# A Strassen form of the second feed-forward products in a two-layer kernel

**Trace summary.** The page is one execution under the profiler, slowest core; times in us unless marked ns, Lnnn a source line. Parts: engine busy times, 40 slices in busy tenths (PEclk is TensorE's granted clock), DMA queues, the critical chain, the costliest instruction groups (busy, mean ns, idle before and its releaser), DMA issues.

```text
span 1541.8 us, 17750 instructions
## 1 busy us (share of the span) xinstructions
PE 1477.3 (96%) x7194; PEld 1181.4 (77%) x7194; DVE 702.8 (46%) x1145; ACT 623.6 (40%) x1186; POOL 134.9 (9%) x74
## 2 busy tenths in 40 slices
PE   6999999999999999999999997999889999999998
PEld 5877777656677788888888886877568888888886
DVE  5445443546533663323232344587544533334343
ACT  7333332566433563221313244455754433133222
POOL 0101111110001201010101000010000001000100
PEclk9999999999999999999999998999989999999999
DMA  6332222111122523232323212231112324233321
GB/s 216 102 96 68 69 110 96 35 48 42 55 80 73 204 83 121 96 96 72 124 78 111 99 37 83 91 110 60 41 30 77 114 68 123 63 101 109 93 71 55
DMA packets 38273, 135.01 MB, mean 88 GB/s; under 512 B 4896, under 2 KB 5280, under 8 KB 37936
## 3 DMA queue, kind: packets, MB, share of 16 engines
q1 hardware_dynamic: 38192, 133.88, 26.5%
HBM read 131.76 MB, written 2.10 MB: 87 GB/s over the span
## 4 chain that ended last, share of the span: by engine, by line
PE 86%; DVE 6%; ACT 5%; issue 1%; DMA 1%; SPq 0%; POOL 0%; DVEq 0%; ACTq 0%
PE bank L1213 13%; PE bank L1214 12%; PE bank L1215 12%; PE bank L1265 9%; PE bank L1266 9%; PE bank L1267 9%; PE bank L1246 3%; PE bank L1248 3%; PE bank L1247 3%; PE bank L1454 1%; DVE w_lo L2021 1%; PE bank L1480 1%; PE bank L1232 1%; PE bank L1234 1%; PE bank L1233 1%
## 5 line engine op out<-in xcount | busy, mean ns | idle before, releaser
L1213 PE MATMUL bank<-h_hi,w_hi 128*128 128x512 f32 x848 | 334.1, 394 | 0.8 <-DVE cat L2478 0.7
L1214 PE MATMUL bank<-h_hi,w_lo 128*128 128x512 f32 x848 | 331.2, 391 | 0.0
L1215 PE MATMUL bank<-h_lo,w_hi 128*128 128x512 f32 x848 | 330.9, 390 | 0.0
L1575 ACT ACTIVATE w_hi<-w_raw 128x1024 fp32r<-128x1024 f32 (+2 forms) x227 | 229.8, 1033 | 248.9 <-PE bank L1267 192.6
L2021 DVE TENSOR_TENSOR w_lo<-w_raw,w_hi 128x1024 fp32r<-128x1024 f32 (+1 forms) x182 | 228.3, 1266 | 182.0 <-ACT w_hi L1575 181.8
L2520 POOL TENSOR_TENSOR w_lo<-w_raw,w_hi 128x1024 fp32r<-128x1024 f32 (+2 forms) x45 | 107.7, 2393 | 1075.5 <-ACT w_hi L1575 1075.5
L1213 PEld LDWEIGHTS bank<-h_hi,w_hi 128*128 128x128 f32 x848 | 159.8, 188 | 38.9 <-issue 5.4
L1215 PEld LDWEIGHTS bank<-h_lo,w_hi 128*128 128x128 f32 x848 | 159.8, 188 | 33.6
L1214 PEld LDWEIGHTS bank<-h_hi,w_lo 128*128 128x128 f32 x848 | 159.9, 189 | 32.3
L1265 PE MATMUL bank<-w_hi,f_hi 128*128 128x512 f32 x432 | 168.2, 389 | 0.0
L1267 PE MATMUL bank<-w_lo,f_hi 128*128 128x512 f32 x432 | 168.1, 389 | 0.0
(11 more groups left out here) (256 smaller groups left out, 2026.7 us busy)
## 6 DMA issues: line engine op xcount, KB each, us to landing
w_raw<-in_wstream SPq DMA_DIRECT2D x224, 512.0 KB, 3.3
x<-in_x SPq DMA_DIRECT2D x8, 512.0 KB, 6.1
w_k<-in_w_k SPq DMA_DIRECT2D x1, 2048.0 KB, 8.2
w_v<-in_w_v SPq DMA_DIRECT2D x1, 2048.0 KB, 8.9
w_raw<-in_wstream SPq DMA_DIRECT2D x8, 256.0 KB, 2.8
out<-acc SPq DMA_DIRECT2D x8, 256.0 KB, 2.0
w_raw<-in_wstream SPq DMA_DIRECT2D x2, 444.0 KB, 4.3
con<-in_constants SPq DMA_DIRECT2D x1, 712.0 KB, 10.0
```

Of the source, the lines that this page charges most:

```text
L1213: self.nc.tensor.matmul(o, hi[:, j, cols], in_hi[:, j, :], start=(j == 0), stop=False)
L1214: self.nc.tensor.matmul(o, lo[:, j, cols], in_hi[:, j, :], start=False, stop=False)
L1215: done = self.nc.tensor.matmul(o, hi[:, j, cols], in_lo[:, j, :], start=False, stop=(j == nk - 1))
L1575: return self.nc.scalar.activation(out, in_, function, **how)
```

**Starting point.**

| what | value |
|---|---|
| median of 3 runs | 1543.75 us (1542.49 to 1543.95) |
| profiled execution, its own time | 1543.56 us |
| its span in the profile | 1541.8 us |
| busy: PE, DVE, ACT, POOL | 1477.3, 702.8, 623.6, 134.9 us |
| granted TensorE clock, mean | 0.988 of full speed |
| chain of waits that ended last | PE 86%, DVE 6%, ACT 5%, issue 1%, DMA 1% |

**Task.**

```python
# first block (D_FF = 2816)
f = (jax.nn.silu(h @ w_ffn_gate[l]) * (h @ w_ffn_up[l])) @ w_ffn_down[l]
x = x + rms_norm(f, norm_ffn_post[l])
# second block (D_FF_2 = 4096)
h2 = _rmsnorm(x, g_ffn)
x = x + jnp.square(jax.nn.relu(h2 @ w_ff1)) @ w_ff2
# then
return _rmsnorm(x, g_final)
```

**Patch.** For 16 of the 22 inner tiles of the first part and 28 of the 32 of the second, four inner tiles at a time, the down product is made by the Strassen-Winograd scheme: the token rows, the inner tiles and the output columns are each halved, and seven products of half blocks, each of two inner tiles, take the place of eight. A group has 7 x 2 output tiles of 6 matmuls each, 84 in all, where four inner tiles took 96. Sums that the scheme needs are made in these places: of f, four of 128x256 for every two inner tiles by VectorE, with seven half tiles to split in place of four; of the weights, eight of 128x512 for each group by GpSimd, in place in the raw buffers, with seven chunks of 128x1024 to split in place of four; of the products, in the PSUM bank: a product is added behind the last one in the same bank, after VectorE has read it, and VectorE reads all 14. The rest (6 and 4 inner tiles) is made as before. In the second part every other chunk of the up weights goes to GpSimd. Each down weight load now brings both column halves of an inner tile, a fourth raw buffer is added, and the groups in which up products and down products alternate are of four. `nc.tensor.matmul(out, a, b)` is a^T b; `PRODUCTS` has the weight part, the part of f, the bank, the output block and the sign.

```diff
@@ -77,8 +77,27 @@
-FFN1_GROUPS = groups_of(D_FF // P, [6, 6, 4, 6])
-FFN2_GROUPS = groups_of(D_FF2 // P, [6, 6, 5, 5, 5, 5])
...
+SEVEN = {1: 4, 2: 7}
+LAST = {1: D_FF // P - 4 * SEVEN[1], 2: D_FF2 // P - 4 * SEVEN[2]}
...
+PRODUCTS = [("b11", 0, "u", (0, 0), 1), ("t1", 3, "l", (1, 1), 1), ("t2", 5, "u", (0, 1), -1),
+            ("b22", 6, "l", (0, 1), 1), ("t3", 4, "u", (1, 1), -1), ("b21", 1, "c", (0, 0), 1),
+            ("t4", 2, "u", (1, 0), 1)]
+PARTS = {"b11": (0, 0), "b22": (1, 1), "t1": (0, 0), "t3": (0, 1), "t2": (1, 1), "b21": (1, 0), "t4": (1, 0)}
+SUMS = ["t1", "t3", "t2", "t4"]
@@ -94,6 +113,10 @@
+    def by_seven(layer, w, t0):
+        for part in PARTS:
+            out[layer].append((layer, part, (w, t0), 2, cols(0, 512)))
@@ -496,7 +571,25 @@
-    def by_row(self, layer, evacuate, nk, src="h", halves=(0, 1), tile_by_tile=False, tag=(), late=(), begun=0):
+    def by_seven(self, layer, g):
+        held = {part: self.next_chunk(f"down {layer}") for part in PARTS}
+        bank_of = {}
+        for q, (part, _, bank, (row, n), _) in enumerate(PRODUCTS):
+            for p in range(2):
+                t = self.t
+                self.t += 1
+                self.part_tile(t, ("part_out", layer, g, q, p), held[part], bank_of.get((bank, p)))
+                bank_of[bank, p] = t
+                to = layer, 2 * row + p, n
+                self.part_out(layer, q, p, t, self.written.get(to))
+                self.written[to] = t
+                if p == 1:
+                    self.freed[held[part]] = t
+                self.bring(PACE)
@@ -763,38 +857,41 @@
+    def up1(self, first, end):
+        for j in range(max(2 * first, AHEAD), 2 * end):
+            finish(self.by_column("up 1", self.up_out if j % 2 else self.gate_out, 1, f0=j // 2))
+    def up2(self, first, end):
+        for f in range(max(first, AHEAD), end):
+            finish(self.by_column("up 2", self.ff_out, 1, f0=f))
+    def ffn(self, layer, up, down_out):
         if layer == 1:
             first = [(self.up_out if j % 2 else self.gate_out, j // 2) for j in range(AHEAD)]
         else:
             first = [(self.ff_out, f) for f in range(AHEAD)]
         finish(self.first_halves(f"up {layer}", 2 * layer - 1, first))
         self.second_halves(2 * layer - 1)
-        for g in range(len(groups) + 1):
-            if g < len(groups):
-                finish(up(g, *groups[g]))
-            else:
-                self.last_up = self.t
-                self.exp_ln_tables()
-            if g:
-                t0, nt = groups[g - 1]
-                last = g == len(groups)
-                rows = self.by_row(f"down {layer}", down_out, nt, src=("f", layer, t0, g - 1), tile_by_tile=last,
-                                   tag=(g - 1,), late=(2, 3) if last and layer == 1 else ())
-                for n, _ in enumerate(rows):
-                    if last and layer == 1 and n in (5, 6):
-                        self.turn(2, n - 5)
+        up(0, 4)
+        for g in range(1, SEVEN[layer]):
+            up(4 * g, 4 * g + 2)
+            self.by_seven(layer, g - 1)
+            up(4 * g + 2, 4 * g + 4)
+        t0, nt = 4 * SEVEN[layer], LAST[layer]
+        up(t0, t0 + 3)
+        self.by_seven(layer, SEVEN[layer] - 1)
+        self.late_gain(layer)
+        up(t0 + 3, t0 + nt)
+        self.last_up = self.t
+        self.exp_ln_tables()
+        rows = self.by_row(f"down {layer}", down_out, nt, src=("f", layer), tile_by_tile=True,
+                           late=(2, 3) if layer == 1 else (), begun=2 if layer == 1 else 4, once=True)
+        for n, _ in enumerate(rows):
+            if layer == 1 and n in (5, 6):
+                self.turn(2, n - 5)
     def stick(self, u):
@@ -1022,7 +1166,8 @@
-ON_POOL = [n % 5 == 4 for n in range(len(CHUNKS))]
+ON_POOL = [c[1] == "b21" if c[1] in PARTS else n % 2 == 1 if c[0] == "up 2" else n % 5 == 4
+           for n, c in enumerate(CHUNKS)]
@@ -1262,11 +1418,39 @@
             done.then_inc(self.k.sem["lin_done"], 1)
+    def part_tile(self, t, key, n, behind):
+        k = self.k
+        _, layer, g, q, p = key
+        part = PRODUCTS[q][1]
+        hi, lo = (a.rearrange("p (k c) -> p k c", k=2) for a in k.halves_of(n))
+        if behind is None:
+            o = self.take_linear(t)
+        else:
+            self.wait_ge("lin_dve", k.dve_count[behind])
+            b = k.core_bank["tile", t] = k.core_bank["tile", behind]
+            self.ends[b] = [("lin_dve", k.dve_count[t])]
+            o = k.banks[b]
+        rows = slice(P * p, P * p + P)
+        for j in range(2):
+            pair = 2 * g + j
+            self.wait_ge("f_lo_made", f_count(layer, 2 * pair + 1))
+            self.chunk_ready(n)
+            in_hi, in_lo = (a[:, pair % 3, part, rows] for a in (k.f_hi, k.f_lo))
+            self.nc.tensor.matmul(o[:, :], in_hi, hi[:, j, :], start=(behind is None and j == 0), stop=False,
+                                  skip_group_check=True)
+            self.nc.tensor.matmul(o[:, :], in_lo, hi[:, j, :], start=False, stop=False, skip_group_check=True)
+            done = self.nc.tensor.matmul(o[:, :], in_hi, lo[:, j, :], start=False, stop=(j == 1),
+                                         skip_group_check=True)
+        done.then_inc(k.sem["lin_done"], 1)
@@ -1601,9 +1785,17 @@
-        self.wait_ge(f"raw_load{n % NRAW}", 16 * (n // NRAW + 1))
+        if CHUNKS[n][1] in SUMS:
+            self.wait_ge("w_sum", sum_count(n))
+        else:
+            self.loaded(n)
         if free is not None:
             self.wait_ge("lin_done", free + 1)
+        if CHUNKS[n][1] in PARTS:
+            for j, raw in enumerate(k.raw_parts(n)):
+                done = self.act(k.halves_of(n)[0][:, HALVES[j]], raw, ACT.Copy)
+            done.then_inc(k.sem["w_hi"], 1)
+            return
         if n in GUESTS:
             if GUESTS[n][0] == "up 1":
@@ -1752,45 +1944,67 @@
-    def f_high(self, f, g, groups, down):
-        k = self.k
-        at = f - groups[g][0] - (D_FF // P if down == "down2_out" else 0)
-        if g > 1:
-            self.wait_ge("lin_done", self.tile(down, g - 2, 1, TT - 1) + 1)
-        self.act(k.f_hi[:, g % 2, at, :], k.ft[:, f % 2, :], ACT.Copy).then_inc(k.sem["f_hi_made"], 1)
+    def ft_free(self, layer, f):
+        if f < 2:
+            if layer == 1:
+                return
+            layer, f = 1, D_FF // P + f
+        f -= 2
+        if in_pair(layer, f) and f % 2 == 0:
+            self.wait_ge("f_comb", 4 * f_pair(layer, f) + 3)
+        else:
+            self.wait_ge("f_lo_made", f_count(layer, f) - (1 if in_pair(layer, f) else 0))
+    def f_high(self, layer, f):
+        k = self.k
+        t = k.ft[:, f % 2, :]
+        if not in_pair(layer, f):
+            m = f - 4 * SEVEN[layer]
+            if m >= 3:
+                self.wait_ge("lin_done", self.tile("part_out", layer, SEVEN[layer] - 1, len(PRODUCTS) - 1, 1) + 1)
+            self.act(k.f_tile(layer, m)[0], t, ACT.Copy).then_inc(k.sem["f_hi_made"], 1)
+            return
+        pair = f // 2
+        hi = k.f_hi[:, pair % 3, :, :]
+        if pair >= 3:
+            self.wait_ge("lin_done", self.tile("part_out", layer, (pair - 3) // 2, len(PRODUCTS) - 1, 1) + 1)
+        if f % 2 == 0:
+            self.act(hi[:, 0, :], t[:, 0:S // 2], ACT.Copy).then_inc(k.sem["f_hi_made"], 1)
+        else:
+            self.act(hi[:, 1:3, :].rearrange("p a c -> p (a c)"), t, ACT.Copy).then_inc(k.sem["f_hi_made"], 1)
+            self.wait_ge("f_comb", 4 * f_pair(layer, f) + 4)
+            self.act(hi[:, 3:7, :].rearrange("p a c -> p (a c)"), k.f_sum[:, :], ACT.Copy).then_inc(
+                k.sem["f_hi_made"], 1)
     def up_out(self, f, t):
-        g = group_of(FFN1_GROUPS, f)
@@ -2031,8 +2245,12 @@
         if not ON_POOL[n]:
             hi, lo = (half[:, 0:size] for half in k.halves_of(n))
             self.wait_ge("w_hi", n + 1)
-            self.tt(lo, k.w_raw[:, n % NRAW, 0:size], hi.bitcast(F32),
-                    ALU.subtract).then_inc(k.sem["w_lo_dve"], 1)
+            if CHUNKS[n][1] in PARTS:
+                for half, raw in zip(HALVES, k.raw_parts(n)):
+                    done = self.tt(lo[:, half], raw, hi[:, half].bitcast(F32), ALU.subtract)
+            else:
+                done = self.tt(lo, k.raw(RAW_OF[n][0])[:, 0:size], hi.bitcast(F32), ALU.subtract)
+            done.then_inc(k.sem["w_lo_dve"], 1)
@@ -2203,52 +2421,82 @@
         self.wait_ge("lin_dve", k.dve_count[t])
         self.tt(m, m, g, ALU.add).then_inc(k.sem["mixed"], 1)
-    def f_low(self, f, g, t0):
-        k = self.k
-        hi = k.f_hi[:, g % 2, f - t0, :]
-        self.wait_ge("f_hi_made", f + 1)
-        self.tt(k.f_lo[:, g % 2, f - t0, :], k.ft[:, f % 2, :], hi.bitcast(F32), ALU.subtract).then_inc(
-            k.sem["f_lo_made"], 1)
+    def f_low(self, layer, f):
+        k = self.k
+        t = k.ft[:, f % 2, :]
+        made, low = f_count(layer, f), k.sem["f_lo_made"]
+        if not in_pair(layer, f):
```

(142 more changed lines are left out.)

179 lines of the change are left out of this document (93 added, 86 removed).

**Predicted.** TensorE was taken to bound both feed-forward parts, so removed matmuls are removed time: 1543.75 us less 29.7 us for 132 matmuls plus 11 us of stalls gives about 1525 us, range 1512 to 1547 us.

**Outcome.** The edit cost 4.2% of the run time.

The kernel became slower: 1607.76 us (median of 4 runs, 1606.31 to 1611.02) against 1543.85 us measured beside it, a ratio of 1.0418 with a 95% interval of 1.0398 to 1.0438. The profiled execution has a span of 1606.6 us where it was 1541.8 us, 64.8 us more, and a mean granted clock of 0.971 where it was 0.988.

The account below looks back on a forecast made before the run.

Parts of the forecast that it names:

- All of the 29.7 us lies on the path: Both feed-forward parts' down products: 132 fewer matmuls at 225 ns save 29.7 us, since TensorE never idles there.
- 1 us of stall on a group, 11 us: Seven products of each of 11 groups: TensorE stalls 1 us a group, 11 us in all.
- but not locally: Within the 19 us of seven products, VectorE has some 17 us of drains and splits, entered about 5 us late.
- The slack: Seven products: a product adding to a bank waits for its drain with four tiles (5.4 us) between.
- Little for waits on GpSimd's sums: Groups' weight sums on GpSimd: waiting for them was given little time, with no separate figure.
- GpSimd's own room: Per group GpSimd makes eight half-chunk sums and one or more splits, about 12 to 17 us, which fits on average.
- The way to slower: Seven products: VectorE, behind splits awaiting GpSimd's sums, costs TensorE 3.5 us or more a group, 38 us; 1552 us; slower 0.17.
- VectorE's load: Second part's groups: with squares and up chunks VectorE comes to some 30 us of 40.5 us, fitting on average.

**Why the prediction was wrong.**

**Main cause.** In the second feed-forward part TensorE waited for VectorE's drains of product banks, because the preparation of the next group's weights (late loads, GpSimd's sums, splits stretched by them) stood in VectorE's queue in front of the drains. TensorE waited 66.1 us there and another 26.7 us went to matmuls that followed more slowly, 22.2 of it at half clock, against 18.9 us saved. With two of the parts waiting only for the loads that they read, the loads of the parts in raw buffers of their own, and the sums cut to a sixteenth of their width (the rest left unsummed), the second part took 344.7 us in place of 418.9. That gives back 74 of the 97 us that were lost against 321.6 us (the 340.5 us of before less the matmuls saved).

**"All of the 29.7 us lies on the path."** The prediction priced 132 matmuls at 225 ns, all on TensorE's path. Right where nothing else holds TensorE. With the seven products in the first part alone, and plain ones in the second, the kernel took 1529.35 us. Of the 13.6 us gained by the start of the second part, 5.9 us are there already at the first f tile of the first part (583.1 us before, 577.2 us after). Up to there TensorE was spared a wait of 2.6 us for a split in the merge gates. The new choice of a slot, the one freed first, lies on that path, but it was not tried alone. The other 7.7 us answer to 48 matmuls of 0.225 us, 10.8 us, less 3.9 us of waits, to within a microsecond.

**"1 us of stall on a group, 11 us."** This is the step that failed: the wait of TensorE for VectorE's drains. In the first part it was 1 us a group. In the second it was 97/7 = 14 us: 9.4 us of waits, 3.8 us of slow matmuls and some rest. The prediction saw the danger: it said that everything fits on average "but not locally", since VectorE has some 17 us of drains and splits within the 19 us of the products and enters them late. But it put 1 us on a group without working the queue through, and asked neither what the splits in front of the drains wait for nor how long they take beside GpSimd. VectorE is busy only 28 to 35 us of 50, which tells nothing of a drain behind a blocked split. The slack was also counted too wide: between the end of a product tile and the next one in its bank lie three tiles (4.05 us), not four (5.4 us). A count of chunks would have told: with eight weight slots, a group of the first part has eight up chunks between its seven products, so the next group's parts are split while up tiles run and no drain is urgent. The second has four, so four of the seven parts are split in the steps of the products, three of them in front of drains that TensorE needs. That this count makes the difference between the two parts fits the traces and was not tried by itself: the second part also gives GpSimd every other up chunk in place of every fifth.

**"Little for waits on GpSimd's sums."** Wrong. With the sums narrow, order and waits kept, the kernel took 1566.0 us, 42 us less. Part is their length, part that a split of 128x512 went from 0.906 back to 0.689 us. The two were not separated. The prediction counted GpSimd's time only against GpSimd's own room, 12 to 17 us a group, and not for what it does to VectorE. The Trainium skill (SBUF — State Buffer, "Who interferes with whom") states that a VectorE instruction with two SBUF inputs contends with a GpSimd instruction that reads SBUF, and that one with at most one SBUF input, outside its 2-port performance modes, does not. The trace agrees on which ones suffer: the splits with two SBUF inputs took up to 1.78 us, while the drains with one input in PSUM stayed at 0.67 to 0.69 us.

**Loads.** The prediction had no term for them; a load takes 3.3 us in the median and the DMA engines were a quarter busy. But four loads of a group need four raw buffers at once, and the last two are issued only when the last up chunk has been split. In one group, followed through the trace, the last load landed at 1343.75 us, while VectorE had been idle in front of the split that needs it since 1339.07 us. Letting two of the parts wait only for the two loads that each reads took 14.8 us off the second part, to 1594.6 us in all, and shifted the wait to the next part. Raw buffers of their own for these loads took another 11.0 us off the second part with whole sums, and 25.5 us (370.2 to 344.7 us) with narrow ones.

**The way to slower** was named rightly in kind, VectorE held in order behind splits that wait for sums, and priced at 3.5 us a group, 1552 us, with a chance of 0.17 for slower. The price had neither the late load, nor the stretched splits, nor the slow matmuls around the stalls, which made up 26.7 us alone.

**VectorE's load.** The prediction put it at "some 30 us of 40.5" in a group. That was about right for unstretched instructions: with narrow sums and own buffers it was 34 us of 50, in groups of some 44 us. As the cause it falls. With drains of a quarter of the width VectorE had 25.0 us less to do in the second part, which still took 408.0 us (1594.3 us in all, 13 us less). With narrow sums and own buffers it had about as much to do, 231.6 us against 234.9 us, and the second part took 344.7 us.

What stays open: the last 23 us of the second part, of which 16.6 us are waits for drains; how much of the sums' 42 us is the stretched splits and how much the sums' own length; the part of the new slot choice in the 5.9 us; and what it costs that GpSimd takes every other up chunk of the second part, which every slow kernel here shared and none tried alone. There too VectorE's splits were stretched: even with narrow sums and own buffers one of 128x1024 took up to 2.58 us, where the median was 1.22 us.

**What to carry to other kernels.**

When fewer matmuls are bought with more preparation, don't weigh the helper engine's load by an average. List, for the stretch in which TensorE depends on it in short steps, what stands in its queue in front of each urgent instruction and what that in turn waits for. The number of buffers (weight slots, raw buffers), set against the chunks of other work between the groups, decides in which stretch the preparation of the next group falls: here the scheme gained with eight chunks between its groups and lost 78 us with four. And stalls of a few us on TensorE should be priced with the slow matmuls around them, here 27 us on top of 66.

**What the runs showed of the hardware.**

- Beside GpSimd's adds of 128x512, VectorE's instructions with two SBUF inputs can take far longer than alone: a split of 128x512 0.69 us alone and up to 1.78 us, an add of 128x256 0.43 us alone and 1.40 us. A drain with one input in PSUM stayed at 0.67 to 0.69 us.
- With stalls of some 2 to 9 us, mostly two or three in each group of 56 us, the mean granted clock of the second part was 0.92, and 112 of 1423 matmuls there followed at 0.38 to 0.43 us in place of 0.227. Behind a stall of 2.79 us the granted clock was 0.96 for 1.4 us and then 0.50 for 3.2 us.
- Making an instruction narrower gives back less than its share: an add of 128x512 with one input in PSUM takes 0.68 us, one of 128x128 0.28 us; GpSimd's add 1.45 us, and 0.27 us for 32 columns.
